# A decoder trunk: the mixer's preparation in another order, with the compressed probabilities between attention's blocks

**Profiler page.** The page is one execution under the profiler, slowest core; times in us unless marked ns, Lnnn a source line. Parts: engine busy times, 40 slices in busy tenths (PEclk is TensorE's granted clock), DMA queues, the critical chain, the costliest instruction groups (busy, mean ns, idle before and its releaser), DMA issues.

```text
span 1513.7 us, 27290 instructions
## 1 busy us (share of the span) xinstructions
PE 1378.3 (91%) x11566; PEld 913.6 (60%) x11624; DVE 947.2 (63%) x1423; ACT 700.1 (46%) x1080; POOL 91.5 (6%) x85
## 2 busy tenths in 40 slices
PE   3999799989999999989998898779999999999992
PEld 1346455434444444434465454369999999999982
DVE  5865677465431354127756675467677778888885
ACT  3344676243310332104347563265556566766662
POOL 0010200320000000120100001300000000000002
PEclk9999799999999999999999899979999999999997
DMA  5430680324320432014210000156678788889975
GB/s 197 181 85 28 218 294 31 125 83 168 125 84 1 166 133 103 0 59 173 87 53 28 1 1 19 38 197 263 243 259 292 283 307 330 312 335 343 343 294 182
DMA packets 37143, 244.65 MB, mean 162 GB/s; under 512 B 5224, under 2 KB 6632, under 8 KB 22560
## 3 DMA queue, kind: packets, MB, share of 16 engines
q1 hardware_dynamic: 29632, 216.62, 39.1%
q0 software_dynamic: 6816, 25.69, 5.3%
q10 hardware_dynamic: 576, 0.64, 0.1%
HBM read 214.40 MB, written 26.44 MB: 159 GB/s over the span
## 4 chain that ended last, share of the span: by engine, by line
PE 75%; DVE 11%; ACT 8%; issue 4%; DMA 1%; POOL 0%; another core or an unknown queue 0%; ACTq 0%; SPq 0%; DVEq 0%; POOLq 0%
PE bank L974 18%; PE bank L975 17%; PE bank L976 17%; PE bank L1168 4%; ACT arena L679 3%; PE bank L1196 3%; PE bank L1226 2%; DVE arena L799 2%; PE bank L537 2%; PE bank L572 2%; PE bank L571 2%; PE bank L573 2%; DVE small L1839 1%; ACT arena L1490 1%; DVE arena L1563 1%
## 5 line engine op out<-in xcount | busy, mean ns | idle before, releaser
L799 DVE SCALAR_TENSOR_TENSOR arena<-arena 128x3072 f16<-128x3072 f32 x86 | 288.8, 3358 | 77.9 <-ACT arena L679 77.3
L679 ACT ACTIVATE arena<-arena 128x3072 f16<-128x3072 f32 x86 | 237.0, 2756 | 0.1
L974 PE MATMUL bank<-arena 128*128 128x512 bf16 (+4 forms) x880 | 211.3, 263 | 8.1 <-DVE arena L1627 4.4
L975 PE MATMUL bank<-arena 128*128 128x512 f16 (+4 forms) x880 | 211.1, 263 | 0.0
L976 PE MATMUL bank<-arena 128*128 128x208 bf16 (+4 forms) x870 | 207.3, 261 | 0.0
L974 PE MATMUL bank<-hh,wring_hi 128*128 128x512 bf16 (+1 forms) x341 | 131.3, 385 | 13.5 <-DVE hl L1577 12.9
L571 PE MATMUL bank<-arena 128*128 128x128 bf16 (+5 forms) x704 | 139.9, 229 | 1.2 <-DVE arena L832 1.2
L974 PE MATMUL bank<-hh,arena 128*128 128x512 bf16 x350 | 133.1, 380 | 7.6 <-DVE hl L1577 6.5
L573 PE MATMUL bank<-arena 128*128 128x128 bf16 (+5 forms) x704 | 139.9, 229 | 0.0
L572 PE MATMUL bank<-arena 128*128 128x128 f16 (+5 forms) x704 | 139.9, 229 | 0.0
L975 PE MATMUL bank<-hl,wring_hi 128*128 128x512 f16 x352 | 135.3, 384 | 4.5 <-DVE hl L1590 3.8
(11 more groups left out here) (288 smaller groups left out, 2551.7 us busy)
## 6 DMA issues: line engine op xcount, KB each, us to landing
arena<-in_ew SPq DMA_DIRECT2D x86, 1536.0 KB, 8.6
arena<-in_dw SPq DMA_DIRECT2D x22, 1536.0 KB, 6.5
wstage<-in_w_chunk SPq DMA_DIRECT2D x44, 512.0 KB, 3.6
expert_results<-iota POOLq DMA_DIRECT2D x9, 2048.0 KB, 22.3
arena<-in_cmp_w SPq DMA_DIRECT2D x2, 2048.0 KB, 9.6
expert_results<-wstage SPq DMA_DIRECT2D x7, 512.0 KB
arena<-in_w_tok SPq DMA_DIRECT2D x2, 1096.0 KB, 5.9
xT<-in_x SPq DMA_DIRECT2D x4, 512.0 KB, 6.7
```

Of the source, the lines that this page charges most:

```text
L679: act.activation(ew_hi_[:, G % EP, :], ew[:, G % ES, :], ACT.Copy, scale=SW).then_inc(M["hi_ready"], 1)
L799: dve.scalar_tensor_tensor(out=ew_lo_[:, G % EP, :], in0=ew[:, G % ES, :], scalar=SW, in1=ew_hi_[:, G % EP, :], op0=ALU.mult, op1=ALU.subt ...
L974: pe.matmul(out, w_hi, x_hi, start=first, stop=False)
L975: pe.matmul(out, w_hi, x_lo, start=False, stop=False)
```

**Starting point.**

| what | value |
|---|---|
| time, median of 3 | 1510.59 us |
| profiled execution: its own time | 1515.59 us |
| profiled execution: span of the trace | 1513.7 us |
| TensorE (PE) busy | 1378.3 us (91%) |
| VectorE (DVE) busy | 947.2 us (63%) |
| ScalarE (ACT) busy | 700.1 us (46%) |
| mean granted TensorE clock | 0.961 |

**Task.**

```python
def recurrent_group(x_in, y_in, ...):
    xc = causal_conv(x_in, conv_w, conv_b)
    return rg_lru(xc, wa, ba, wx, bx, lam) * jax.nn.gelu(y_in)

def rg_lru(x, wa, ba, wx, bx, lam):
    r = jax.nn.sigmoid(block_diag(x, wa, ba))
    i = jax.nn.sigmoid(block_diag(x, wx, bx))
    log_a = -LRU_C * r * jax.nn.softplus(-lam)
    a = jnp.exp(log_a)
    b = jnp.sqrt(-jnp.expm1(2.0 * log_a)) * (i * x)
    # h[t] = a[t] * h[t-1] + b[t]

def compress(kv, pos_emb, w1, w2):      # windows of 32 tokens, stride 16: 31 of them
    ...
    return jax.nn.gelu(flat @ w1) @ w2

# in the sparse attention, for each of 6 heads
gates = jax.nn.sigmoid(g_in + gate_b)
p_c = masked_softmax(s_c, cmp_end <= qpos)       # compressed branch, 31 keys
out = gt[..., 0:1] * o_c + gt[..., 1:2] * o_s + gt[..., 2:3] * o_w
```

**Change tried.** PREPARE is reordered: x, kc, vc, ks and kw are projected as before, then y, then q; the recurrence's gates, decay and root come early, both compressions' gelus and y's gelu stand together, and q's rotations come last. The recurrence keeps its factor in yl instead of tmp, so y's copy waits for the scan to have read it. The gates' sigmoid becomes an Exp on ScalarE with an addition and a reciprocal on VectorE. The compressed probabilities leave the list: VectorE makes them after the maxima of attention's block 1, and TensorE transposes two heads' ahead of each of blocks 2, 3 and 4. The recurrence's last product is split over blocks 12 and 20 (it was whole in block 4). The recurrence's weights are loaded earlier.

```diff
@@ -70,7 +70,7 @@
 
 FEAT = [("qdn", 0, P, 0), ("qdn", 1, Q_RANK - P + ROPE, 0), ("kvdn", 0, P, 0),
         ("x", 0, P, 0), ("x", 1, P, 0), ("kc", 0, P, 0), ("vc", 0, P, 0), ("ks", 0, P, 0), ("kw", 0, P, 0),
-        ("q", 0, P, 0), ("q", 1, P, 0), ("q", 2, P, 0), ("y", 0, P, 0), ("y", 1, P, 0)]
+        ("y", 0, P, 0), ("y", 1, P, 0), ("q", 0, P, 0), ("q", 1, P, 0), ("q", 2, P, 0)]
 NF = len(FEAT)
 
 
@@ -80,23 +80,23 @@
     ("feat", 0), ("feat", 1), ("squares", "q"),
     ("feat", 2), ("norm", "q"), ("squares", "kv"),
     ("feat", 3), ("norm", "kv"), ("rope", ("kpe", 0)),
-    ("feat", 4), ("conv", 0), ("uq", 0), ("uq", 1),
-    ("feat", 5), ("conv", 1), ("uq", 2), ("uq", 3),
-    ("feat", 6), ("rope", ("kc", 0)), ("uq", 4), ("uq", 5),
-    ("feat", 7), ("uk", 0), ("rope", ("ks", 0)),
-    ("feat", 8), ("win", 0), ("uk", 1),
-    ("feat", 9), ("rope", ("kw", 0)), ("wtok", 0), ("uk", 2),
-    ("feat", 10), ("hid", 0), ("rope", ("q", 0)), ("lru_gates", 0), ("lru_gates", 1), ("lam", 0),
-    ("feat", 11), ("cmp", 0), ("rope", ("q", 1)), ("win", 1), ("uv", 0), ("uv", 1),
+    ("feat", 4), ("conv", 0), ("conv", 1),
+    ("feat", 5), ("uk", 0), ("lru_gates", 0), ("rope", ("kc", 0)),
+    ("feat", 6), ("uk", 1), ("lru_gates", 1), ("lam", 0),
+    ("feat", 7), ("rope", ("ks", 0)), ("uk", 2), ("lru_decay", 0),
+    ("feat", 8), ("win", 0), ("rope", ("kw", 0)), ("wtok", 0), ("lru_root", 0),
+    ("feat", 9), ("uq", 0),
+    ("feat", 10), ("hid", 0), ("uq", 1), ("uq", 2),
+    ("feat", 11), ("cmp", 0), ("win", 1), ("rope", ("q", 0)), ("uq", 3),
+    ("feat", 12), ("hid", 1), ("gelu_y", 0), ("rope", ("q", 1)), ("uq", 4),
+    ("feat", 13), ("cmp", 1), ("uq", 5), ("uv", 0), ("uv", 1),
     ("tok", 0), ("rope", ("q", 2)), ("uv", 2), ("uv", 3),
-    ("tok", 1), ("hid", 1), ("cmp_scores", 0), ("cmp_max", 0),
-    ("tok", 2), ("cmp", 1), ("lru_decay", 0),
-    ("tok", 3), ("gates", 0), ("cmp_probs", 0), ("lru_root", 0),
-    ("feat", 12), ("turn_cmp", 0),
-    ("feat", 13), ("gelu_y", 0),
+    ("tok", 1), ("cmp_scores", 0), ("cmp_max", 0),
+    ("tok", 2),
+    ("tok", 3), ("gates", 0),
 ]
 
-HID_BESIDE = {("feat", 10): 0, ("tok", 1): 1}
+HID_BESIDE = {("feat", 10): 0, ("feat", 12): 1}
 NW = NF + KC
 WS, WR = 2, 3
 SW, SX = 256.0, 16.0
@@ -122,6 +122,8 @@
 ITEMS = 2 * TT
 
 ND = NU * TT
+
+CMP_TURNS = {2: (0, 1), 3: (2, 3), 4: (4, 5)}
 
 
 def head_of(u, ab):
@@ -982,7 +984,7 @@
             pe.wait_ge(*ready("first_consts"))
             for l in range(DEPTH):
 
-                place[0] = 1
+                place[0] = 7
                 if l == 0:
                     b = take(("ssq", l, "mix"), ("rms", l, "mix"))
                     pe.wait_ge(*ready("summed", KC - 1))
@@ -1126,18 +1128,21 @@
                         pe.matmul(b[:, :], lruw[:, w, c, :], tmp[:, c, :], start=True,
                                   stop=True).then_inc(*signal("lru_mm", l, c, w))
 
-                def turn_cmp(_):
+                def turn_cmp(heads):
 
                     pe.wait_ge(*ready("pc", l))
-                    for h in range(HEADS):
-                        b = take(("pct", l, h), ("pct", l, h))
+                    for h in heads:
+                        if h < 2:
+                            emptied(6 + h)
+                        else:
+                            pe.wait_ge(*ready("pct", l, h - 2))
                         for i in range(TT):
-                            mm = pe.transpose(b[0:NCMP, i * P:(i + 1) * P], Sc[:, i, h, :], ident[:, :])
+                            mm = pe.transpose(out_bank[h % 2][0:NCMP, i * P:(i + 1) * P], Sc[:, i, h, :], ident[:, :])
                         mm.then_inc(*signal("pct_mm", l, h))
 
                 part = {"feat": feat, "tok": tok, "rope": rope_turn, "norm": latent_sum, "uq": uq,
                         "uk": uk, "uv": uv, "cmp": compress_out, "cmp_scores": cmp_scores,
-                        "lru_gates": lru_gates, "turn_cmp": turn_cmp}
+                        "lru_gates": lru_gates}
                 for step, which in PREPARE:
                     if step in part:
                         part[step](which)
@@ -1203,15 +1208,13 @@
                     chunk, opens, closes = pair_out(u)
                     ob = out_bank[chunk % 2]
                     if opens and kb == 0:
-                        if u < 2 * 2:
-                            emptied(6 + chunk % 2)
                         before = {5: None, 6: None, 7: 5, 2: 6, 3: 7, 4: 2}[chunk]
                         if before is not None:
                             pe.wait_ge(*ready("mix", l, before))
                         if kind == "nsa":
+                            pe.wait_ge(*ready("pct", l, HEADS - 1))
                             for ab in range(2):
                                 h = head_of(u, ab)
-                                pe.wait_ge(*ready("pct", l, h))
                                 pe.matmul(ob[ab * HD:(ab + 1) * HD, :], vcs[0:NCMP, ab * HD:(ab + 1) * HD],
                                           PTc[0:NCMP, h, :], start=True, stop=False)
                     if kb == 0:
@@ -1229,6 +1232,8 @@
                         mm.then_inc(*signal("pv", l, u))
 
                 for g in range(ND + 3):
+                    if g in CMP_TURNS:
+                        turn_cmp(CMP_TURNS[g])
                     if g < ND:
                         scores(g)
                     if g >= 3:
@@ -1354,6 +1359,8 @@
                     name, c, rows, p0 = FEAT[j]
                     act.wait_ge(*ready("w_used", NW * l + j))
                     b = bank[ring_of[("feat", l, j)]]
+                    if name == "y":
+                        act.wait_ge(*ready("lru_scan", l, c))
                     if (name, c) == ("qdn", 1):
                         rows = Q_RANK - P
                         act.activation(kpe[NOPE:DQK, :], b[NOPE:DQK, :], ACT.Copy,
@@ -1430,7 +1437,8 @@
 
                 def gates_sigmoid(_):
                     act.wait_ge(*ready("gate_sum", l))
-                    act.activation(vtok[:, :, 2 * P:], vtok[:, :, 2 * P:], ACT.Sigmoid).then_inc(*signal("gates", l))
+                    act.activation(ginv, vtok[:, :, 2 * P:].rearrange("p i (h b) -> p i h b", b=3), ACT.Exp,
+                                   scale=-1.0).then_inc(*signal("gates", l))
 
                 def lru_gates(c):
 
@@ -1448,10 +1456,9 @@
                     act.wait_ge(*ready("decay", l))
                     act.wait_ge(*ready("lru", l, LC - 1, 1))
 
-                    act.wait_ge(*ready("roped", l, "q", 2))
                     for c in range(LC):
                         act.activation(xl[:, c, 0:T], sq[:, c, :], ACT.Exp, scale=lc[:, 10 + c:11 + c])
-                        act.activation(tmp[:, 2 + c, :], sq[:, c, :], ACT.Tanh,
+                        act.activation(yl[:, c, :], sq[:, c, :], ACT.Tanh,
                                        scale=lc[:, 12 + c:13 + c]).then_inc(*signal("lru_tanh", l, c))
 
                 def cmp_max(_):
@@ -1461,19 +1468,18 @@
                 def lru_root(_):
                     for c in range(LC):
                         act.wait_ge(*ready("lru_square", l, c))
-                        act.activation(tmp[:, 2 + c, :], tmp[:, 2 + c, :],
+                        act.activation(yl[:, c, :], yl[:, c, :],
                                        ACT.Sqrt).then_inc(*signal("lru_root", l, c))
 
-                def turn_cmp(_):
-                    for h in range(HEADS):
+                def turn_cmp(heads):
+                    for h in heads:
                         act.wait_ge(*ready("pct_mm", l, h))
-                        act.copy(PTc[0:NCMP, h, :],
-                                 bank[ring_of[("pct", l, h)]][0:NCMP, :]).then_inc(*signal("pct", l, h))
+                        act.copy(PTc[0:NCMP, h, :], out_bank[h % 2][0:NCMP, :]).then_inc(*signal("pct", l, h))
 
                 part = {"feat": feat, "tok": tok, "lam": decay_rate, "wtok": wtok_upper, "squares": latent_squares, "norm": latent_root,
                         "uq": uq, "uk": uk, "uv": uv, "hid": compress_hidden, "cmp": compress_out, "gelu_y": gelu_y,
                         "gates": gates_sigmoid, "lru_gates": lru_gates, "lru_decay": lru_decay, "cmp_max": cmp_max,
-                        "lru_root": lru_root, "turn_cmp": turn_cmp}
+                        "lru_root": lru_root}
                 for step, which in PREPARE:
                     if step in part:
                         part[step](which)
@@ -1790,16 +1798,19 @@
                     for c in range(LC):
                         dve.wait_ge(*ready("lru_tanh", l, c))
                         link(dve.tensor_tensor(sq[:, c, :], xl[:, c, 0:T], xl[:, c, 0:T], ALU.mult))
-                        dve.scalar_tensor_tensor(out=tmp[:, 2 + c, :], in0=sq[:, c, :], scalar=1.0,
-                                                 in1=tmp[:, 2 + c, :], op0=ALU.add,
+                        dve.scalar_tensor_tensor(out=yl[:, c, :], in0=sq[:, c, :], scalar=1.0,
```

(27 more changed lines are left out.)

**Effect.** The kernel now needs 0.8% more time.

| kernel | median us | range | ratio to the kernel before, 95% interval |
|---|---|---|---|
| before | 1510.55 | 1510.13 to 1512.01 | 1 |
| changed | 1522.83 | 1522.26 to 1523.90 | 1.008 (1.0063 to 1.0098) |

The medians are of 4 runs each. The changed kernel is slower by 12.3 us. The two traces differ by only 7.1 us (spans of 1513.7 and 1520.8), because the traced execution of the kernel before took 1515.59 us by its own time, 5 us over its median; the traced one of the changed kernel took 1522.55.

What follows compares the result with a forecast made beforehand. The prediction took TensorE to bound the kernel where the change acts. It summed 3 us net from both layers' gains and rotation costs and 4 from the clock, 7 us off 1510.6, to 1504 us, range 1493 to 1513.

Steps and rivals of the forecast that it cites:

- The wait at the start of attention isn't removed, it changes its cause, about 4 us.: TensorE's 4.7 us wait on the first exponentials becomes about 4 us, transposes waiting for compressed probabilities behind four maxima.
- The transposes are moved and not saved.: TensorE's transposes of the compressed probabilities go ahead of attention's scores; the move itself was to save no time.
- From the last projection to the third block's scores, 1 us gained.: Counted on that stretch, from preparation into attention, about 1 us gained in each layer.
- Four rotations that follow their own projection cost 3 to 3.6 us a layer.: In the preparation, ks, kw, q0 and q1 each wait some 0.9 us for a ScalarE copy and handover.
- The strongest way to the other side: VectorE crowded by the early recurrence, the lower halves of weights late, 1517 us.: Early recurrence steps crowd VectorE in five projections from the second x chunk; 1517 us; chance of slower by over 0.2%: 0.18.
- The clock returns about 4 us in the second layer, since the second gap goes.: Clock at 0.50 from 840 to 845 us, behind the second gap; the moved product returns most of 5 us lost.
- The gelus and two loads leave the start of attention, and the recurrence's product no longer holds up the softmax: up to 3.6 us a layer.: At attention's start, ScalarE loses gelus and loads (163.25 to 167.0 us); moving VectorE's recurrence product gives up to 3.6 us.

**Why the prediction was wrong.**

The forecast was 1504 us; the change took 1522.83 us, 12.3 us over the 1510.55 before. The main cause is in the start of attention, where ScalarE's copies stood behind the wrong work: about 14 us. The compressed probabilities of six heads are transposed on TensorE ahead of the scores of blocks 2, 3 and 4, two heads a time, and ScalarE copies each pair behind the exponentials of that block. The next pair's transposes need the banks that those copies empty, so each block's scores, maximum, exponentials and copies had to end before TensorE could go on. In layer 0 this ran from scores at 168.31 over the maximum at 170.21, the exponentials at 170.80 and the copies at 171.93 to the next transposes at 172.63. With the copies alone moved ahead of the exponentials, the kernel took 1508.35 us in place of 1522.67; with the old order of the preparation the same move took it from 1513.61 to 1499.50. That is 14 us either way by the medians (10 and 15 us by the ratios to the kernel before, as the runs were spread over two chips). The second cause, about 9 us (8 and 13 by the ratios), is one step of the new order of the preparation: the recurrence's gates stood on TensorE before VectorE had ended the convolution that they read. With the gates one projection later as well as the copies first, the kernel took 1496.81 in place of 1508.35 us.

Step by step:

- *The wait at the start of attention isn't removed, it changes its cause, about 4 us.* Right. It was 4.7 us on exponentials and is 5.4 us (layer 0) and 4.5 us (layer 1) on the compressed probabilities, which VectorE ends at 166.41, behind the first four maxima.
- *The transposes are moved and not saved.* This is the step that failed most. For the first pair it counted the wait for the probabilities; what the second and third pair wait for in the new place, the copies of the pair before, it put at nothing. They brought 4.6 us of waits a layer (2.45 and 2.17 us in layer 0), and these kept TensorE's clock low: over the 33 us behind the second layer's first scores it was 0.69 and 0.74 of full speed in two traces, against 0.90 with the copies first. The Trainium skill, "PSUM — Partial Sum Buffer", in "Engine vs sequencer instructions", says that the queues of ScalarE and VectorE are strictly first in, first out. The trace agrees: the copies at 171.93 start only when block 2's exponentials are through, though their transposes were done at 168.38 (166.47 + 1.91).
- *From the last projection to the third block's scores, 1 us gained.* Wrong by 1.8 us in the trace: the first scores came 1.70 us sooner (159.89 against 161.59), the third block's 0.79 us later (168.31 against 167.52). The count also ended there, and both waits for copies lie behind it.
- *Four rotations that follow their own projection cost 3 to 3.6 us a layer.* Right in mechanism and close in size: 2.9 us, up to 0.8 us each. The kernel that took 1496.81 us still had them, 2.9 us a layer, so they alone don't make the order slow.
- *The strongest way to the other side: VectorE crowded by the early recurrence, the lower halves of weights late, 1517 us.* The crowding was real, at another place than named. No wait of TensorE for weights shows in the preparation. What was late was the first convolution: VectorE was behind with the last step of a key's rotation (kpe, 3.35 us from 58.92) and a weight chunk, and TensorE stood 2.9 us for it in each layer. The sum put it at nothing, and a dip of the clock behind it came on top (with the copies first: 0.72 from 66 to 72 us, and 1.00 with the gates later).
- *The clock returns about 4 us in the second layer, since the second gap goes.* Wrong. The second gap, 3.5 us on a scaled block, shrank to 0.5 us, but the waits for the probabilities and for the copies took its place; from 840 to 845 us the clock was 0.50 as before, and TensorE busy for 3.69 of the 5 us where it had been busy throughout. Over the 33 us behind the second layer's first scores the clock was 0.69 before, and 0.69 and 0.74 in two traces of the changed kernel: at most 1 or 2 us came back (an estimate: 0.05 of 33 us). Against the kernel before, the loss is thus in waits: TensorE was idle for 10.6 us more of the span, at a mean clock of 0.966 against 0.961.
- *The gelus and two loads leave the start of attention, and the recurrence's product no longer holds up the softmax: up to 3.6 us a layer.* They left, and TensorE's waits for scaled blocks fell from 1.2 us to none in layer 0 and from 3.5 to 0.5 us in layer 1. But the exponentials that came 6.11 us sooner brought nothing, since TensorE stood at the transposes; the third block's scores came 0.79 us later than before. The Trainium skill, "ScalarE activation tables: per-element evaluation and per-set limits", in "What a function is on this engine", puts a change of set at one load of 1283 ns; the trace agrees, with loads of 1.28 us, 9 of them in each layer from the preparation to the first exponential before and 5 after.

What added up: 1510.6 before, plus 14 for the copies' place, plus 9 for the order of the preparation, less about 11 for the rest of the change, is 1523. The 11 us are the difference to the kernel with the old order and the copies first (1499.50 us, a ratio of 0.9918). That kernel still has the gelus, the gelu load and the exp load at the start of attention, so their leaving isn't what gained there. In its trace layer 0's first scores come at 157.48 us in place of 161.59, since the compressed probabilities and their transposes are out of the preparation. How the 11 us split between that and the moved product was not tried.

**What to carry to other kernels.**

When work is moved between the stages of a pipeline that several engines walk, follow the moved work's own result through every queue until its buffer is free: an instruction that takes 1 us can cost a whole round trip if its reader stands behind work that depends on what was issued after it. Put the step that empties a buffer ahead of the step that needs the next scores. And ask of each producer that is moved earlier on one engine whether the engine that feeds it has got there; here a 2.9 us wait, with the clock behind it, cost 5 to 6 us a layer.

**What the runs showed that was not expected.**

- The granted clock multiplied short waits. With the gates one projection later, 2.9 us of waiting a layer went and 11.5 us of time in all, 5.8 a layer; with the copies first, 4.6 us of waiting a layer and 14.3 us in all, 7.2 a layer. In both, the clock in the stretch behind the wait was higher without it (0.72 to 1.00 from 66 to 72 us; 0.69 and 0.74 to 0.90 over 33 us of the second layer's attention). Against the kernel before, whose attention starts with gaps of its own, the clock was no lower.
- The profile put the 2.9 us wait for the convolution under "issue", naming nothing that ended it; it took the end of the convolution on VectorE, 0.10 us before TensorE went on, to name it.
- Traces of one kernel differ in where the dips fall: from 66 to 72 us the changed kernel's first trace shows a clock of 1.00 behind the wait for the convolution, and the kernel with the copies first 0.72 behind the same wait. The timed runs, and the second layer (0.72 from 726 to 732 us in that first trace), had to settle what the first trace alone left open.
